# Expert weights in units of two ring slots, with the contraction index permuted

**Profiler page.** One profiled execution on the slowest core, in us unless ns is written; L12 is line 12 of the kernel. 1 busy time (PEld: TensorE's weight loads), 2 busy tenths in 40 slices (PEclk: granted clock), 3 DMA queues, 4 the chain that ended last, 5 costly groups with the idle time before them and its releaser, 6 DMA issues.

```text
span 1257.0 us, 16212 instructions
## 1 busy us (share of the span) xinstructions
PE 1201.1 (96%) x6281; PEld 597.2 (48%) x6281; DVE 306.6 (24%) x772; ACT 152.1 (12%) x338; POOL 20.9 (2%) x33
## 2 busy tenths in 40 slices
PE   3999899989999999999999999999999999999996
PEld 0888788545444444444444444444444444444443
DVE  0545564061111111121111111121111111121113
ACT  2214751130000000000000000000100000000001
POOL 1012000000000000000000000000000000000000
PEclk9999999997999999999999999999999999999999
DMA  9995444985999999999999999999999999999990
GB/s 354 345 345 176 134 136 134 362 331 229 406 417 417 418 418 418 418 418 418 418 418 417 419 417 418 418 418 418 417 417 417 417 417 418 417 417 418 418 393 35
DMA packets 106322, 460.61 MB, mean 366 GB/s; under 512 B 8746, under 2 KB 33746, under 8 KB 72469
## 3 DMA queue, kind: packets, MB, share of 16 engines
q1 hardware_dynamic: 103328, 456.18, 91.0%
q10 hardware_dynamic: 2965, 4.05, 1.0%
HBM read 459.15 MB, written 1.05 MB: 366 GB/s over the span
## 4 chain that ended last, share of the span: by engine, by line
PE 91%; DVE 3%; ACT 2%; DMA 2%; issue 1%; SPq 0%; DVEq 0%
PE ps L646 36%; PE ps L671 18%; PE ps L601 10%; PE ps L417 10%; PE ps L609 5%; PE ps L636 5%; PE ps L536 2%; DMA ring<-in_w_ada 2%; PE ps L658 1%; ACT z_q L1371 1%; PE ps L505 1%; PE ps L415 1%; ACT z_p L1233 1%; PE ps L513 0%; PE ps L461 0%
## 5 line engine op out<-in xcount | busy, mean ns | idle before, releaser
L646 PE MATMUL ps<-ring,z_attn 128*64 128x512 f32 x2048 | 455.0, 597 | 0.0
L646 PEld LDWEIGHTS ps<-ring,z_attn 128*64 128x64 f32 x2048 | 141.7, 137 | 307.9 <-issue 307.9
L671 PE MATMUL ps<-ring,z_q 128*64 128x512 f32 x1024 | 226.8, 594 | 15.9 <-ACT z_q L1371 15.9
L417 PE MATMUL ps<-z_h,ring 128*128 128x256 f32 x672 | 149.1, 383 | 1.1 <-DVE z_h L731 1.1
L671 PEld LDWEIGHTS ps<-ring,z_q 128*64 128x64 f32 x1024 | 84.6, 137 | 137.5 <-issue 114.9
L417 PEld LDWEIGHTS ps<-z_h,ring 128*128 128x128 f32 x672 | 128.1, 192 | 20.0 <-DVE mod_a L726 1.3
L601 PEld LDWEIGHTS ps<-z_t,z_h 128*128 128x128 f32 x1056 | 123.7, 196 | 26.0 <-issue 26.0
L601 PE MATMUL ps<-z_t,z_h 128*128 128x64 f32 x1056 | 128.0, 281 | 0.0
L1098 DVE TENSOR_SCALAR z_attn<-ps 128x512 f32<-128x512 f32 x32 | 22.1, 691 | 412.2 <-PE ps L646 412.2
L1369 ACT ACTIVATE z_attn<-z_attn 128x512 f32<-128x512 f32 x32 | 20.2, 631 | 817.3 <-DVE z_attn L1098 817.3
L1111 DVE COPY z_q<-ps 128x512 f32<-128x512 f32 x32 | 22.1, 691 | 231.2 <-PE ps L671 231.2
(11 more groups left out here) (238 smaller groups left out, 555.6 us busy)
## 6 DMA issues: line engine op xcount, KB each, us to landing
ring<-in_w_e SPq DMA_DIRECT2D x384, 1024.0 KB, 14.4
ring<-in_w_ada SPq DMA_DIRECT2D x24, 1024.0 KB, 6.5
ring<-in_w_in SPq DMA_DIRECT2D x22, 1024.0 KB, 12.0
ring<-in_w_out SPq DMA_DIRECT2D x4, 1024.0 KB, 5.0
z_attn<-in_x ACTq DMA_DIRECT2D x1, 1024.0 KB, 5.2
z_gate<-in_x ACTq DMA_DIRECT2D x1, 1024.0 KB
out<-z_lru ACTq DMA_DIRECT2D x2, 512.0 KB, 2.7
ring<-in_w_rg SPq DMA_DIRECT2D x2, 256.0 KB, 8.8
```

The costliest lines, as they stand in the source:

```text
L417: mm = pe.matmul(dst, w[:, k, i * P:(i + 1) * P], h_t[:, k, :], start=(k == 0), stop=(k == KT - 1))
L646: mm = pe.matmul(ps[64 * c:64 * (c + 1), 4 + b, :], hsel[:, k, :], w[:, b * D + 512 * c:b * D + 512 * (c + 1)], start=False, stop=(k == KT ...
L671: mm = pe.matmul(ps[64 * c:64 * (c + 1), 6, :], act_t[:, k % 4, k // 4, :], w[:, (k % 2) * D + 512 * c:(k % 2) * D + 512 * (c + 1)], start ...
```

**Old kernel.**

- median time of three runs: 1249.39 us
- span of the profiled execution: 1257.0 us
- PE busy: 1201.1 us, 96%
- PE weight load busy: 597.2 us, 48%
- DVE, ScalarE, GpSimd busy: 24%, 12%, 2%
- queue of the weight transfers: 103328 packets, 456.18 MB, 91.0% of 16 engines
- rate of the transfers in the expert stage: 417 to 418 GB/s in most slices
- granted TensorE clock: 0.99 on the mean
- line 646 (first product), 671 (second), 601 (gather): 36%, 18%, 10% of the chain

**Task.**

```python
def moe_ffn(h, w_router, b_router, w_e1, b_e1, w_e2, b_e2):   # w_e1 (32, 1024, 2048), w_e2 (32, 1024, 1024)
    logits = h @ w_router + b_router
    top_v, top_i = lax.top_k(logits, 4)
    top_w = jax.nn.softmax(top_v, axis=-1)
    ...
    # for each expert e, with the tokens idx that chose it and their weights wts:
        xb = h_pad[idx]
        gu = xb @ w_e1[e] + b_e1[e]
        g, u = jnp.split(gu, 2, axis=-1)
        g = jnp.minimum(g, 7.0)
        u = jnp.clip(u, -7.0, 7.0)
        act = g * jax.nn.sigmoid(1.702 * g) * (u + 1.0)
        out = act @ w_e2[e] + b_e2[e]
    # out * wts is added to the rows of the tokens
```

**Modification.**

`w_e1` moves in four units and `w_e2` in two for each expert. A unit is 2 MB and fills two neighbouring slots. In a unit of `w_e1`, partition p takes rows 2p and 2p+1 of a block of 256, 16 KB in one piece; in a unit of `w_e2`, rows 2p and 2p+1 of each of two blocks of 256, two pieces of 8 KB. A slot i of the pair so holds the rows of parity i. The stationary operand of the gather and the input of the four transposes are read with a step of two elements (`pairs`), so that the partitions hold the same rows. SyncE waits for both slots of a unit, TensorE waits once for a unit, and still counts each chunk as used by itself.

```diff
-        def wait_expert_chunk(eng, r, m, turn):
+        def wait_expert_unit(eng, r, m, turn):
             n = MIXER_CHUNKS + r * EXPERT_CHUNKS + m
+            assert n % 2 == 0
             eng.wait_ge(landed[n % RING], turn * (16 * TURNS) + 16 * loads(n))
...
-            w_e1 = a["w_e1"][0].rearrange("e (k p) n -> e k p n", p=P)
-            w_e2 = a["w_e2"][0].rearrange("e (c k p) n -> e c p k n", k=2, p=P)
+            w_e1 = a["w_e1"][0].rearrange("e (j p i) n -> e j p (i n)", i=2, p=P)
+            w_e2 = a["w_e2"][0].rearrange("e (j h p i) n -> e j p h (i n)", h=2, i=2, p=P)
             def experts(turn, q, p):
                 for r in range(UNROLL):
-                    for m in range(EXPERT_CHUNKS):
+                    for m in range(0, EXPERT_CHUNKS, 2):
                         n = MIXER_CHUNKS + r * EXPERT_CHUNKS + m
-                        sp.wait_ge(chunk_used, turn * (UNROLL * EXPERT_CHUNKS) + (n - RING + 1))
-                        slot = ring[:, n % RING, :]
+                        sp.wait_ge(chunk_used, turn * (UNROLL * EXPERT_CHUNKS) + (n - RING + 2))
+                        unit = ring[:, n % RING:n % RING + 2, :]
                         if m < E1_CHUNKS:
-                            src = w_e1[bass.ds(q * UNROLL + r, 1), m].rearrange("e p n -> (e p) n")
+                            unit = unit.rearrange("p i n -> p (i n)")
+                            src = w_e1[bass.ds(q * UNROLL + r, 1), m // 2].rearrange("e p n -> (e p) n")
                         else:
-                            slot = slot.rearrange("p (k n) -> p k n", k=2)
-                            src = w_e2[bass.ds(q * UNROLL + r, 1), m - E1_CHUNKS].rearrange("e p k n -> (e p) k n")
-                        sp.dma_start(slot, src).then_inc(landed[n % RING], 16)
+                            src = w_e2[bass.ds(q * UNROLL + r, 1), (m - E1_CHUNKS) // 2].rearrange("e p h n -> (e p) h n")
+                        sp.dma_start(unit, src).then_inc(landed[n % RING], 16)
...
+            def pairs(tile, k):
+                at = 2 * P * (k // 2) + k % 2
+                return tile[:, at:at + 2 * P - 1:2]
             def gather(count):
                 pe.wait_ge(picked, count)
                 for k in range(KT):
                     for t in range(TT):
-                        mm = pe.matmul(ps[:, 7, k * BLOCK:(k + 1) * BLOCK], h2[:, t, k * P:(k + 1) * P], pick[:, t, :],
+                        mm = pe.matmul(ps[:, 7, k * BLOCK:(k + 1) * BLOCK], pairs(h2[:, t, :], k), pick[:, t, :],
                                        start=(t == 0), stop=(t == TT - 1))
...
-                        wait_expert_chunk(pe, r, k, turn)
+                        if k % 2 == 0:
+                            wait_expert_unit(pe, r, k, turn)
...
                     for c in range(4):
-                        mm = pe.transpose(ps[:, 6 - c // 2, c % 2 * P:(c % 2 + 1) * P], g_u[:, c * P:(c + 1) * P], ident[:, :])
+                        mm = pe.transpose(ps[:, 6 - c // 2, c % 2 * P:(c % 2 + 1) * P], pairs(g_u, c), ident[:, :])
...
                     for k in range(KT):
-                        if k % 2 == 0:
-                            wait_expert_chunk(pe, r, E1_CHUNKS + k // 2, turn)
+                        if k % 4 == 0:
+                            wait_expert_unit(pe, r, E1_CHUNKS + k // 2, turn)
```

**Forecast.** The prediction took TensorE to bound the expert stage, with no wait for weight transfers. It added 0 us for the transfers and 0 us for the stepped reads to 1249.4 us, giving 1249.4 us, range 1246 to 1275 us.

**After the run.** The edit cost 0.55% of the run time.

Over 20 runs each, the changed kernel took 1257.3 us (median, 1254.73 to 1265.47) and the kernel before 1250.78 us (1248.13 to 1258.9). The ratio is 1.0055, 95% interval [1.0031, 1.0078]: slower, by about 6.9 us. Some executions of either kernel (8 of 20 before, 9 of 20 after) take about 8 us longer at a lower mean granted clock (0.990 or 0.991, where the others have 0.995 to 0.998); the profiled execution of before was one of them, with the clock at half from about 282 to 295 us, and that of after was not, so their spans of 1257.0 and 1255.3 us say nothing of the change.

The account below looks back on a forecast made before the run.

Parts of the forecast that it names:

- likeliest case: Whole kernel: time within 0.2% of the forecast 1249.4 us, chance 0.68; faster by over 0.2% had 0.07, slower 0.25.
- TensorE sets the time, and nothing waits for a weight transfer: Expert stage: 29.78 us an expert on TensorE; from 320 to 1240 us it waits only for ScalarE, 15.4 us.
- the time of an expert that is not TensorE's: Chain around 640 us: all but 0.4 us of it is made of its pieces alone.
- Quicker transfers bring nothing: Expert weight transfers: quicker transfers change nothing, since nobody waits for them; 0 us.
- Near the end a unit needs about 22 us, of the 33 that the ring covers: Weight ring: units issued at least 33 us ahead need about 22 us; some 11 us left, so 0 us.
- A read with a step of 8 bytes keeps its pace: 0 us: Gather products and four transposes on TensorE: reads with a step of two elements stay at 116 ns each; 0 us.
- The strongest way to slower: such a load takes twice the 116 ns, 1387 us: Gather and transposes: doubled weight loads add 134 us, first gather 4 us; slower by over 0.2% had chance 0.25.

**Why the prediction was right in its range and wrong in its likeliest case.**

The forecast was 1249.4 us, 1246 to 1275, with "within 0.2%" as the likeliest outcome. The kernel took 1257.3 us against 1250.78 us, 0.55% more. The time is inside the range, and the likeliest case did not come. That it is inside owes nothing to a forecast of what the read costs: the range reached up to 1275 us to allow for a dearer weight load, and no term in it stood for the 6 us that came.

**The main cause.** The gather reads its stationary operand, 128 columns of float32, with a step of two elements. That takes 122 ns a product where it took 116 ns. For 32 products an expert this is 3.91 in place of 3.72 us, and one expert 29.97 in place of 29.78 us; the 31 intervals between gathers grew by 6.13 us together. The first gather, outside them, has 3.72 us after and 3.52 us with the step taken back, so the sum is 6.3 us, 0.50%, inside the measured interval of 0.31 to 0.78%. With this step alone in the old kernel an expert took 29.97 us, its executions averaged 6.0 to 6.8 us more than those of the old kernel at the same mean granted clock, and the ratio of times was 1.0038 [1.0007, 1.007]; with the new transfers alone the gather fell back to 3.71 us and the ratio was 1.0002 [0.9969, 1.0036].

**"TensorE sets the time, and nothing waits for a weight transfer": right.** The only wait that the profile shows for TensorE from 320 to 1240 us is again that for ScalarE's copy, 13.3 us after and 15.4 us before. One reading beside it was short: the time of an expert that is not TensorE's was put at 0.4 us, and the chain before has 0.7 us, 0.39 us of ScalarE's copy and 0.31 us in which TensorE idles around it.

**"Quicker transfers bring nothing": right, and it is where the gain of the large units went.** The 1 MB transfers ran at 417 to 418 GB/s and fell behind, from 9.2 to 19.7 us between issue and landing. In 2 MB units, with the old reads, they ran at 418 to 426 GB/s in most slices and landed after some 10 to 12 us at every stage, for the 422.5 GB/s that 12.58 MB in 29.78 us needs. Nobody waited for them, and the time stayed the same.

**"Near the end a unit needs about 22 us, of the 33 that the ring covers": right in its sense, off in size.** It landed after 11.5 us. The 22 us were the 19.7 us of the old transfers and 2.5 us for the added half of a unit; with the large units that growth to 19.7 us was gone.

**"A read with a step of 8 bytes keeps its pace: 0 us": wrong, and this is the step that failed.** The read costs 6 ns more a product, 6.3 us in all. It was put at 0 without a row to show it. What the runs showed in its place is a price by the 16-byte line: with steps of 2, 3, 4 and 8 elements a product took 122, 179, 239 and 244 ns for 64, 96, 128 and 128 lines, 1.87 to 1.91 ns a line in the experts, and 1.81 ns with a step of four in the first gather at half the clock; the product with neighbouring elements takes 116 ns at the full clock and 210 ns at half of it. The interval is, within some 6%, the longer of the two. A step of two lies 6 ns over the edge at 2.4 GHz and below it at 1.2 GHz, where the gather took 6.69 us with it and 6.72 us without.

The Trainium skill, in "SBUF — State Buffer", section "Door 1: The DMA port swizzle", says that SBUF has 16-byte lines, that consecutive accesses to the same line run at full bandwidth if at least two fall in a line, and that each move to a new line costs. These runs agree with the line as the unit (239 and 244 ns at steps of four and eight, both with 128 lines), and nearly with the two: two elements in a line lose 5% here, 122 ns for 116. The same note gives four float32 as the reach of a free stride; a step of four took 239 ns against 116 ns in this kernel, so the measurement decides against that reading.

**"The strongest way to slower: such a load takes twice the 116 ns, 1387 us": right in kind, far off in size.** Doubling is what a step of four does (239 ns), not a step of two (122 ns); the mis-sized term is 6 ns where 116 was put. The same rival also priced the transposes, and they cost 0: with the step in them alone they took 0.07 us more, the idle time ahead of the next product shrank by about as much, and an expert stayed at 29.78 us.

**What to carry to other kernels.**

Before a permuted layout is bought for the sake of the transfers, ask whether anything waits for them, and where the permutation is paid: here it was paid in the stationary reads of the busiest engine, 32 times an expert. In a run of short products whose weight loads follow one another without a gap, as in this gather (128 x 128 float32 loaded for 64 columns), count the 16-byte lines that a partition's 128 elements touch and set 1.9 ns a line against the interval that the chain shows: two float32 to a line cost 5% here, one to a line doubled the gather. The price was measured in this gather alone. Transfers that land later and later, as here from 9.2 to 19.7 us, run at their limit even while nobody waits; here units of 2 MB with rows twice as long ended that (11.1 to 11.5 us). A kernel that has used up its ring should gain by it in time, but no run here shows that.

**What the runs showed that had not been expected.**

The sparse reads cost more than their own pieces. With a step of four elements in the gather of the old kernel, the gather itself grew by 3.94 us an expert, but the expert from 29.78 to 35.11 us (663.15 - 628.04), by 5.33 us. Windows of that kernel (the stretch, its length, busy us and instructions of PE, PE's weight loads, DVE, ACT and POOL, then granted clock, DMA share and GB/s):

```profile
628.04:631.80 3.76, 3.76 (x17) 3.76 (x17) 2.67 (x4) 0.63 (x1) 0.00 (x0) 1.00 1.02 409
631.80:635.70 3.90, 3.90 (x18) 3.90 (x18) 0.00 (x0) 0.00 (x0) 0.00 (x0) 0.60 1.03 413
635.70:637.12 1.42, 1.28 (x7) 0.91 (x6) 1.12 (x2) 0.49 (x2) 0.00 (x0) 0.50 0.96 384
637.12:640.00 2.88, 2.88 (x8) 0.99 (x10) 0.00 (x0) 0.28 (x1) 0.00 (x0) 0.60 0.10 40
640.00:645.00 5.00, 5.00 (x26) 1.72 (x22) 0.00 (x0) 0.00 (x0) 0.00 (x0) 1.00 0.67 234
```

The granted clock, full in the first half of the gather, fell to half (0.50, 1.2 GHz) in its second half and rose again only in the product with `w_e2` behind it, whose piece was 8.22 us in place of 7.09 (9.19 us one expert earlier, 7.73 us one later); the transposes took 0.87 in place of 0.46 us. TensorE had been busy by the profile all through (3.90 of 3.90 us), but a product started only every 239 ns instead of every 116. The gather itself hardly gained by the full clock: its two halves of 3.76 and 3.90 us hold about as many products each (17 and 18 by the rows). With a step of three the clock counts for a little: the gather took 5.74 us wholly at the full clock and 6.09 us at a mean granted clock of 0.84, as it should if a product takes 179 ns at the full clock and 210 ns at half. With the step of two the clock stayed at 1.00 in the gather.
